# Two attentions of a two-layer stack on Trainium2: masks moved from TensorE to GpSimd selections, and the second attention run in groups of two head pairs

## The chip, the cores and the metric

The kernel runs on one core of one Trainium2 chip. The metric is the device time of one execution in microseconds, the median of three runs. The page and the trace come from one further execution under the hardware profiler.

## What is computed

256 tokens of width 1024 go through six residual blocks: stick-breaking attention, a gated convolutional MLP, forgetting attention, the same kind of MLP, sliding-window attention and a gated recurrence. The change touches the first and the third. Both have 16 heads of width 64.

```python
strict = jnp.arange(Q_BLOCK)[:, None] > jnp.arange(Q_BLOCK)[None, :]
...
        z = jnp.einsum('bhtd,bhsd->bhts', qb, kd)
        log_keep = jnp.where(strict, jax.nn.log_sigmoid(-z), 0.0)
        later = lax.cumsum(log_keep, axis=3, reverse=True) - log_keep
        attn = jnp.where(strict, jnp.exp(jax.nn.log_sigmoid(z) + later), 0.0)
        out = jnp.einsum('bhts,bhsd->bhtd', attn, vd)
...
        logits = (jnp.einsum('bhtd,bhsd->bhts', qb, kb)
                  + fcum[:, :, lo:hi, None] - fcum[:, :, None, :hi])
        causal = (lo + jnp.arange(Q_BLOCK))[:, None] >= jnp.arange(hi)[None, :]
        p = jax.nn.softmax(jnp.where(causal, logits, -jnp.inf), axis=-1)
```

The first two lines of masks (log_keep and attn) belong to the first attention, the last to the second.

## The kernel before, in words

Every engine's program is written out by hand, and semaphores tie them together. All weights pass through one stream of 134 units of 128 x 2048 floats. SyncE loads a unit into one of three `raw` slots. ScalarE copies it to `w_hi` (L528, in the code `split_to`, `split_hi`), VectorE makes `w_lo = raw - w_hi` (L1060), and TensorE multiplies in three products per tile (L1848 to L1850, `product3`). TensorE has always another piece of this stream to do, and the attention steps are put between the pieces.

First attention (`stick`). Heads go in pairs p = 0 to 7, pairs in groups g of two. A group has three units: queries, keys and values. Once keys of the group are there, TensorE does `mask_rows` (L2240: an identity times a matrix of 0 and -1e30, written into the diagonal blocks of four PSUM banks), `outs_group` of the group before (L2276, L2278: probabilities times values) and `logits` (L2249, L2252). ScalarE then makes exp and ln of each pair (`soft`, L737 to L739, semaphore `ln`). VectorE adds the positive part of the logits (`keep`, L1328), splits the softplus values into a rounded and a remaining part (L1333, L1334, semaphore `split`), and TensorE sums them over later keys with a triangular matrix (`later`, L2261, L2262), five pieces of the stream after the logits for the first pair of a group and nine after them for the second. ScalarE takes the exponential (`probs`, L746, semaphore `prob`), which the next group's `outs_group` needs. `LATER = {15: 0, 19: 1, 27: 2, 31: 3, 39: 4, 43: 5}` gives the pieces ahead of which `later` stands; a piece is 12 products.

VectorE's order in a group is: keys, `out_lo` of the group before, `w_lo` of a unit, `keep(2g)`, `w_lo` of a unit, `keep(2g + 1)`, queries of the next group, `w_lo` of a unit.

GpSimd has a long preparation in its queue: constants for the first attention, then, after the first row scales, the masks of all later stages (`mask_causal`, `mask_window`, `sel`, and seven levels of `mask_level`, L417 and L442), six small loads and two larger ones (L466 to L468). Behind these it does nothing in the first attention before `post_scales(0)`.

Second attention (`fox`). Per pair TensorE does forget rows (L2354), causal mask (L2356), logits (L2224), the transposes of the pair before (`turn_probs`, L2201), two pieces, the outputs of the pair before (`outs`, L2213, L2215), two pieces. VectorE takes the row maxima (L1365, L1366), ScalarE exponentials with sums (L786), VectorE normalizes (L1384), ScalarE copies the transposed probabilities (L799).

Of the kernel before, what the change touches and what calls it, by code (L numbers as in the profile page):

```python
# [30 lines left out]
P = 128  # L31
D = 1024
T = 256
# [55 lines left out]
def build(nc, stream, pvec, post_g, x_in, wf, bf, b_in, b_out, sinks, gnorm, pos, out):  # L89
    with ExitStack() as ctx:  # L90
# [27 lines left out]
        mask_stick = sb("mask_stick", [P, 384], BF16)  # L118
# [85 lines left out]
        sz = {n: sem(f"stick_{n}") for n in ("logit", "ln", "split", "later", "prob", "out", "ohi", "olo")}  # L204
# [204 lines left out]
        def _(pool):  # L409
# [12 lines left out]
            nc.gpsimd.memset(mask_stick[:, :], 0.0).then_inc(pool_step, 1)  # L422
            nc.gpsimd.memset(neg_tri[:, :], -1.0).then_inc(pool_step, 1)
            pool.wait_ge(pool_step, 5)
            keep(ident_b[:, :], ALU.not_equal, 1.0, 0, [[-1, P]], 1).then_inc(first_consts, 1)
            for a in (0, 256):
                keep(mask_stick[:, a:a + P], ALU.is_gt, NEG, 0, [[1, P]], -1).then_inc(first_consts, 1)
# [10 lines left out]
            done = 11  # L438
# [47 lines left out]

            post_scales(0)
# [24 lines left out]
        def _(act):  # L512
# [214 lines left out]
            def stick():  # L727
# [13 lines left out]
                def probs(p):  # L741

                    act.wait_ge(s["later"], p + 1)
                    if p >= 2:
                        act.wait_ge(s["out"], p // 2)
                    nc.scalar.activation(st_prob[p % 2], psD[:, 2 * (p % 2):2 * (p % 2) + 2, 0:384], ACT.Exp).then_inc(s["prob"], 1)  # L746
# [46 lines left out]
            def probs_turned(w, p):  # L793

                s = sm[w]
                act.wait_ge(s["turned"], p + 1)
                if p >= 2:
                    act.wait_ge(s["out"], p - 1)
                nc.scalar.activation(pair_pT[w][p % 2], psD[:, 2 * (p % 2):2 * (p % 2) + 2, 0:384], ACT.Copy).then_inc(s["pT"], 1)  # L799

            def fox():
# [3 lines left out]
                def out_hi(p):  # L805

                    act.wait_ge(s["out"], p + 1)
                    nc.scalar.activation(oT_hi[:, p, :], psD[:, 2 * (p % 2), 0:T], ACT.Copy).then_inc(s["ohi"], 1)
# [11 lines left out]
                for p in range(H // 2):  # L820
                    if p:
                        probs_turned(0, p - 1)
                    pair_exps(0, p)
                    split_to(u0 + p + 5)
                    if p:
                        out_hi(p - 1)
                    if p % 2 == 0:
                        values_evac(p // 2)
                probs_turned(0, 7)
                out_hi(7)  # L830
# [56 lines left out]
            act.wait_ge(first_consts, 4)  # L887
# [152 lines left out]
        def _(dve):  # L1040
# [268 lines left out]
            def stick():  # L1309
# [14 lines left out]
                def keep(p):  # L1324
# [3 lines left out]
                    settle(V.scalar_tensor_tensor(part, psD[:, 2 * (p % 2):2 * (p % 2) + 2, 0:384], 0.0, part, ALU.max, ALU.add))  # L1328
# [15 lines left out]
                for g in range(4):  # L1344
                    keys(g)
                    if g:
                        out_lo(g - 1)
                    split_to(u0 + 3 * g + 5)
                    keep(2 * g)
                    if g < 3:  # L1350
                        split_to(u0 + 3 * g + 6)
                    keep(2 * g + 1)
                    if g < 3:
                        queries(g + 1)
                    split_to(u0 + 3 * g + 7)
                    if g == 1:
                        rope_angles()
# [42 lines left out]
            def fox():  # L1400
# [3 lines left out]
                def out_lo(p):  # L1404

                    dve.wait_ge(s["ohi"], p + 1)
                    V.tensor_tensor(oT_lo[:, p, :], psD[:, 2 * (p % 2), 0:T], oT_hi[:, p, :].bitcast(F32), ALU.subtract).then_inc(s["olo"], 1)

                for p in range(H // 2):
                    pair_max(0, p)  # L1410
                    split_to(u0 + p + 4)
                    if p in (1, 3, 5):
                        fox_keys((p + 1) // 2)
                    normalize(0, p)
                    if p:
                        out_lo(p - 1)
                split_to(u0 + 12)
                out_lo(7)
# [424 lines left out]
        def _(pe):  # L1843
# [360 lines left out]
            def outs(w, p):  # L2204
# [3 lines left out]
                if w == 0 and p % 2 == 0:  # L2208
                    pe.wait_ge(chunk_freed_s, S_FREED[E0["fox_kv"] + p + 1])
                o = [psD[DH * r:DH * r + DH, 2 * (p % 2), 0:T] for r in range(2)]  # L2210
                first = [(p // 4 if w else 2 * p + r) * DH for r in range(2)]
# [15 lines left out]
            def stick():  # L2227
# [6 lines left out]
                def mask_rows(g):  # L2234

                    for p in (2 * g, 2 * g + 1):
                        if g:
                            pe.wait_ge(s["prob"], p - 1)
                        for z in logit_banks(p):
                            MM(diagonal(z), ident_b[:, :], diagonal(mask_stick[:, :]), start=True, stop=False, skip_group_check=True)  # L2240

                def logits(g):

                    pe.wait_ge(chunk_freed_v, V_FREED[e0 + 3 * g + 1])
                    for p in (2 * g, 2 * g + 1):
                        zs = logit_banks(p)
                        for r, z in enumerate(zs):
                            rows = slice(DH * r, DH * r + DH)
                            MM(z[:, 0:T], kT[rows, p, 0:P], qT[rows, p, :], start=False, stop=False, skip_group_check=True)  # L2249
# [48 lines left out]
                pe.wait_ge(first_consts, 4)  # L2298
# [32 lines left out]
            def fox():  # L2331
# [10 lines left out]
                def out_ready(p):  # L2342

                    pe.wait_ge(s["olo"], p)

                def logits(p):

                    if p >= 2:
                        out_ready(p - 1)
                    if p % 2 == 0:  # L2350
                        pe.wait_ge(chunk_freed_v, V_FREED[e0 + p])
                    zs = [psD[:, 2 * (p % 2) + r, :] for r in range(2)]
                    for r, z in enumerate(zs):
                        MM(z[:, 0:384], sel_r[:, 2 * p + r, :], neg_f_all, start=True, stop=False, skip_group_check=True)  # L2354
                    for z in zs:
                        MM(diagonal(z), ident_b[:, :], diagonal(mask_causal[:, :]), start=False, stop=False, skip_group_check=True)  # L2356
                    pair_logits(zs, p, p).then_inc(s["logit"], 1)
# [28 lines left out]
                for p in range(7):  # L2386
                    g = p // 2
                    logits(p)
                    if p:
                        turn_probs(0, p - 1)  # L2390
                    if p % 2 == 0:
                        vals(g, 2)
                        vals(g, 3)
                    else:
                        keys(g + 1, 2)
                        keys(g + 1, 3)
                    if p:
                        outs(0, p - 1)
                    if p == 6:
                        break  # L2400
                    if p % 2 == 0:
                        keys(g + 1, 0)
                        keys(g + 1, 1)
                    else:
                        vals(g + 1, 0)
                        vals(g + 1, 1)
                out_ready(2)
                piece(0, 0, (0, 1))
                piece(0, 1, (0, 1))
                logits(7)  # L2410
                turn_probs(0, 6)
                out_ready(4)
                piece(0, 0, (2, 3))
                piece(0, 1, (2, 3)).then_inc(unit_done, 1)
                outs(0, 6)
# [4 lines left out]
                turn_probs(0, 7)  # L2420
                piece(1, 0, (2, 3))
                piece(1, 1, (2, 3)).then_inc(unit_done, 1)
                outs(0, 7)
                out_ready(6)
                for c in range(2):
                    piece(c, 0, (4, 5))
                out_ready(7)
                for c in range(2):
                    piece(c, 0, (6,))
                out_ready(8)  # L2430
# [344 lines left out]
```

## Time and profile before

| | |
|---|---|
| median of 3 runs | 879.39 us (879.27 to 879.51) |
| profiled execution, its own time | 879.21 us |
| its span, first to last instruction | 877.5 us |
| TensorE busy | 864.6 us, 99% |
| VectorE, ScalarE, GpSimd busy | 676.3, 515.6, 50.3 us |
| mean granted TensorE clock | 0.999 |

The span is 1.7 us shorter than the time of the same execution. Busy time counts overlapping instructions once, and a matmul's row runs past the start of the next, so the pace of TensorE is read from the distance between starts.

### The profile page before, as it was taken

How to read it: one execution, taken by the hardware profiler on the slowest of the kernel's cores; microseconds unless marked ns; L12 is line 12 of the kernel's file. 1: busy time of each engine (PE TensorE's matmuls, PEld its weight loads, DVE VectorE, ACT ScalarE, POOL GpSimd, SP SyncE). 2: the span in 40 equal slices, each digit the busy share in tenths (PEclk: the TensorE clock that was granted, in tenths of full speed). 3: DMA queues.
4: the chain of work that ended last, by engine and by line, in shares of the span. 5: the costliest groups of instructions: out<-in, count | busy, mean ns of one | idle time of the engine just before them, and what ended most of it. 6: DMA issues, size and time to landing. Idle time of an engine off the chain costs nothing.

```text
span 877.5 us, 15051 instructions
## 1 busy us (share of the span) xinstructions
PE 864.6 (99%) x5840; PEld 754.4 (86%) x5840; DVE 676.3 (77%) x942; ACT 515.6 (59%) x754; POOL 50.3 (6%) x86
## 2 busy tenths in 40 slices
PE   8999999999999999999999999999999999999997
PEld 8999889888888899888798888888888778998885
DVE  5766469888888986656589888879878877699684
ACT  6655657765655774555486655656736757542452
POOL 3910000000000010000010000000100001000000
PEclk9999999999999999999999999999999999999999
DMA  8553425555455445242456365354353333562321
GB/s 295 205 174 139 145 96 204 204 199 206 170 193 201 154 164 218 103 144 96 145 204 239 145 217 207 151 204 179 110 209 138 104 140 121 189 212 89 133 97 49
DMA packets 21977, 144.64 MB, mean 165 GB/s; under 512 B 2831, under 2 KB 3103, under 8 KB 5280
## 3 DMA queue, kind: packets, MB, share of 16 engines
q1 hardware_dynamic: 20448, 139.47, 44.3%
q0 software_dynamic: 1328, 4.32, 1.5%
q8 instruction: 41, 0.67, 0.3%
q14 instruction: 16, 0.13, 0.0%
q10 hardware_dynamic: 144, 0.04, 0.0%
HBM read 142.78 MB, written 1.05 MB: 164 GB/s over the span
## 4 chain that ended last, share of the span: by engine, by line
PE 88%; DVE 6%; issue 2%; ACT 1%; DMA 1%; POOL 0%; SPq 0%; DVEq 0%; POOLq 0%; ACTq 0%
PE psC L1937 15%; PE psC L1848 12%; PE psC L1849 11%; PE psC L1850 11%; PE psC L1940 8%; PE psD L1848 5%; PE psD L1849 4%; PE psD L1850 4%; PE psC L1967 2%; PE psC L1969 2%; PE psC L1976 2%; PE psD L2224 2%; DVE arena L1257 2%; PE psD L2201 1%; PE psD L2213 1%
## 5 line engine op out<-in xcount | busy, mean ns | idle before, releaser
L1060 DVE TENSOR_TENSOR w_lo<-raw,w_hi 128x2048 fp32r<-128x2048 f32 x125 | 285.8, 2288 | 54.3 <-ACT w_hi L528 53.6
L528 ACT ACTIVATE w_hi<-raw 128x2048 fp32r<-128x2048 f32 x125 | 238.5, 1912 | 71.4 <-PE psC L1850 44.1
L1937 PE MATMUL psC<-xT,w_hi 128*128 128x512 f32 x640 | 200.8, 395 | 0.0
L1940 PEld LDWEIGHTS psC<-xT,w_lo 128*128 128x128 f32 x640 | 120.2, 188 | 28.3
L1940 PE MATMUL psC<-xT,w_lo 128*128 128x256 f32 x640 | 125.7, 278 | 0.0
L1937 PEld LDWEIGHTS psC<-xT,w_hi 128*128 128x128 f32 x640 | 98.6, 189 | 1.2
L1848 PE MATMUL psC<-xT,w_hi 128*128 128x256 f32 x320 | 92.1, 288 | 0.0
L1849 PE MATMUL psC<-xT,w_hi 128*128 128x256 f32 x320 | 90.5, 283 | 0.0
L1850 PE MATMUL psC<-xT,w_lo 128*128 128x256 f32 x320 | 90.5, 283 | 0.0
L1848 PE MATMUL psD<-w_hi,oT_hi 128*128 128x512 f32 x208 | 81.4, 391 | 0.6 <-DVE oT_lo L1271 0.6
L1849 PE MATMUL psD<-w_lo,oT_hi 128*128 128x512 f32 x208 | 81.0, 390 | 0.0
L1850 PE MATMUL psD<-w_hi,oT_lo 128*128 128x512 f32 x208 | 81.0, 389 | 0.0
L1257 DVE SCALAR_TENSOR_TENSOR arena<-arena,pv 128x254 f32<-128x254 f32 (+1 forms) x176 | 75.2, 480 | 5.4 <-DVE arena L1257 1.8
L1848 PE MATMUL psC<-w_hi,xT 128*128 128x256 f32 (+1 forms) x224 | 76.3, 340 | 0.7 <-issue 0.7
L1850 PE MATMUL psC<-w_hi,xT 128*128 128x256 f32 (+1 forms) x224 | 73.7, 329 | 0.0
L1849 PE MATMUL psC<-w_lo,xT 128*128 128x256 f32 (+1 forms) x224 | 73.6, 329 | 0.0
L1848 PEld LDWEIGHTS psC<-xT,w_hi 128*128 128x128 f32 x320 | 61.2, 191 | 1.3 <-issue 1.3
L660 ACT ACTIVATE arena<-arena,pv 128x256 f32<-128x256 f32 x88 | 47.8, 593 | 24.6 <-DVE arena L1247 24.6
L1849 PEld LDWEIGHTS psC<-xT,w_hi 128*128 128x128 f32 x320 | 61.3, 192 | 0.0
L1850 PEld LDWEIGHTS psC<-xT,w_lo 128*128 128x128 f32 x320 | 61.3, 191 | 0.0
L672 ACT ACTIVATE arena<-psC 128x512 f32<-128x512 f32 x40 | 23.9, 597 | 51.4 <-PE psC L1940 51.4
L1848 PEld LDWEIGHTS psC<-w_hi,xT 128*128 128x128 f32 x224 | 42.5, 190 | 5.9 <-issue 1.2
(327 smaller groups left out, 1522.3 us busy)
## 6 DMA issues: line engine op xcount, KB each, us to landing
raw<-stream SPq DMA_DIRECT2D x130, 1024.0 KB, 4.8
gbc<-post_g POOLq DMA_DIRECT2D x6, 512.0 KB, 4.5
h<-x_in SPq DMA_DIRECT2D x2, 512.0 KB, 4.5
raw<-stream SPq DMA_DIRECT2D x4, 256.0 KB, 6.3
out<-h SPq DMA_DIRECT2D x3, 256.0 KB, 2.0
arena<-b_in POOLq DMA_DIRECT2D x1, 640.0 KB, 5.9
out<-h SPq DMA_DIRECT2D x2, 128.0 KB, 2.0
pv<-pvec POOLq DMA_DIRECT2D x1, 176.0 KB, 5.0
```

What stands on the lines that cost most here:

```text
L528: nc.scalar.activation(w_hi[:, slot, :], raw[:, raw_slot, :], ACT.Copy).then_inc(hi_done, 1)
L660: ins = nc.scalar.activation(cv[:, par, g, a, :], xs[:, g, a, :], ACT.Identity, scale=pv[:, bass.ds(at + 2, 1)], bias=pv[:, bass.ds(at + 3 ...
L672: nc.scalar.activation(x_low[:, g], psC[:, at:at + 2, T:2 * T], ACT.Copy).then_inc(f["lower"], 1)
L1060: V.tensor_tensor(w_lo[:, slot, :], raw[:, raw_slot, :], w_hi[:, slot, :].bitcast(F32), ALU.subtract).then_inc(lo_done, 1)
L1257: ins = V.scalar_tensor_tensor(y, xs[:, g, a, 0:T - back], pv[:, bass.ds(at + 2 - back, 1)], y, ALU.mult, ALU.add)
L1848: MM(out, lhs[0], rhs[0], start=start, stop=False, skip_group_check=True)
L1849: MM(out, lhs[0], rhs[1], start=False, stop=False, skip_group_check=True)
L1850: return MM(out, lhs[1], rhs[0], start=False, stop=stop, skip_group_check=True)
L1937: MM(psC[:, up_bank(e, a), :], hi[:, k, a * P:a * P + P], xT[:, kk_, :, :].rearrange("p i t -> p (i t)"), start=(kk_ == 0), stop=False, sk ...
L1940: ins = MM(psC[:, up_bank(e, a), 0:T], lo[:, k, a * P:a * P + P], xT[:, kk_, 0, :], start=False, stop=(kk_ == KT - 1), skip_group_check=True)
L1967: MM(out(a), hi[:, k, a * P:a * P + P], xt[0][:, kk_, :], start=(kk_ == 0 and a % 2 == 0), stop=False, skip_group_check=True)
L1969: MM(out(a), lo[:, k, a * P:a * P + P], xt[0][:, kk_, :], start=False, stop=False, skip_group_check=True)
```

## The change

In the first attention no mask is multiplied in. VectorE's `keep` ends after the addition and signals `kept`. GpSimd sets the diagonal blocks of the softplus values above the diagonal to 0 by two `affine_select` instructions on 128 x 2 x 128 floats (`clear_sums`) and signals `cleared`. VectorE's new step `cut` waits for that and makes the two parts. GpSimd does the same to the exponentials (`clear_probs`) between ScalarE's `probs` and TensorE's `outs_group`. In the second attention the pairs go in groups of two as in the first, with the outputs of a group written to one bank; its masks stay matmuls.

```diff
+            def clear_sums(p):
+                pool.wait_ge(sz["kept"], p + 1)
+                for a in (0, 2 * P):
+                    ins = keep(st_soft[p % 2][:, :, a:a + P], ALU.is_gt, 0.0, 0, [[0, 2], [1, P]], -1)
+                ins.then_inc(sz["cleared"], 1)
+            def clear_probs(p):
+                pool.wait_ge(sz["exp"], p + 1)
+                for a in (0, 2 * P):
+                    ins = keep(st_prob[p % 2][:, :, a:a + P], ALU.is_gt, 0.0, 0, [[0, 2], [1, P]], -1)
+                ins.then_inc(sz["prob"], 1)
+            for g in range(4):
+                clear_sums(2 * g)
+                clear_sums(2 * g + 1)
+                clear_probs(2 * g)
+                clear_probs(2 * g + 1)
             post_scales(0)
...
-                    settle(V.scalar_tensor_tensor(part, psD[:, 2 * (p % 2):2 * (p % 2) + 2, 0:384], 0.0, part, ALU.max, ALU.add))
+                    V.scalar_tensor_tensor(part, psD[:, 2 * (p % 2):2 * (p % 2) + 2, 0:384], 0.0, part, ALU.max, ALU.add).then_inc(s["kept"], 1)
+                def cut(p):
+                    part = st_soft[p % 2]
+                    dve.wait_ge(s["cleared"], p + 1)
...
                     keep(2 * g)
                     if g < 3:
                         split_to(u0 + 3 * g + 6)
+                    cut(2 * g)
                     keep(2 * g + 1)
                     if g < 3:
                         queries(g + 1)
+                    cut(2 * g + 1)
                     split_to(u0 + 3 * g + 7)
...
-                        mask_rows(g)
                         if g:
                             outs_group(g - 1)
                         logits(g)
...
+                for g in range(4):
+                    forget_rows(g)
+                    if g:
+                        outs_group(g - 1)
+                    logits(g)
+                    vals(g, 2)
+                    vals(g, 3)
+                    if g == 3:
                         break
+                    for i in range(4):
+                        keys(g + 1, i)
+                    turn_probs(0, 2 * g)
+                    turn_probs(0, 2 * g + 1)
+                    vals(g + 1, 0)
+                    vals(g + 1, 1)
+                out_ready(3)
```

VectorE in the first group of the first attention, before: addition, the two parts, then `w_lo` of unit 5, then the second pair.

```order
L1328 SCALAR_TENSOR_TENSOR arena<-psD,arena 128x768 [waits stick_ln]
L1333 CAST oT_hi<-arena 128x768 [waits dve_step]
L1334 TENSOR_TENSOR oT_lo<-arena,oT_hi 128x768 [waits dve_step]
L1060 TENSOR_TENSOR w_lo<-raw,w_hi 128x2048 [waits hi_done]
L1328 SCALAR_TENSOR_TENSOR arena<-psD,arena 128x768 [waits stick_ln]
```

The same place after the change:

```order
L1343 SCALAR_TENSOR_TENSOR arena<-psD,arena 128x768 [waits stick_ln]
L1075 TENSOR_TENSOR w_lo<-raw,w_hi 128x2048 [waits hi_done]
L1353 CAST oT_hi<-arena 128x768 [waits stick_cleared]
L1354 TENSOR_TENSOR oT_lo<-arena,oT_hi 128x768 [waits dve_step]
L1343 SCALAR_TENSOR_TENSOR arena<-psD,arena 128x768 [waits stick_ln]
L1331 SCALAR_TENSOR_TENSOR qT<-psC,scale_row 128x512 [waits unit_done]
L1353 CAST oT_hi<-arena 128x768 [waits stick_later,stick_cleared]
```

The two parts of the first pair now stand behind a `w_lo` and behind a wait for GpSimd. This holds in groups 0, 1 and 2.

GpSimd after the change, at the end of its preparation (`mask_level` is the masks of the last block, `wf` to `pvec` are loads):

```order
L416 AFFINE_SELECT mask_level<-mask_level 128x64
L462 DMA arena<-wf 128x8x16 x2
L462 DMA bf_sb<-bf 16x1 x2
L462 DMA sink_bc<-sinks 128x16
L462 DMA gn_bc<-gnorm 128x128
L463 DMA gbc<-post_g 128x1024
L464 DMA pv<-pvec 128x352
L416 AFFINE_SELECT arena<-arena 128x2x128 [waits stick_kept]
L416 AFFINE_SELECT arena<-arena 128x2x128
L416 AFFINE_SELECT arena<-arena 128x2x128 [waits stick_kept]
```

Before, nothing of the first attention stood behind the loads; now its 32 selections do.

TensorE at a pair of the second attention, before (transposes of the pair before directly behind the logits):

```order
L2354 MATMUL psD<-oT_lo,oT_hi 128x384 x2
L2356 MATMUL psD<-mask_causal,ident_b 128x2x128 x2
L2224 MATMUL psD<-kT,qT 128x128 x2
L2224 MATMUL psD<-kT,qT 128x256 x2
L2201 MATMUL psD<-ident,arena 128x128 x6
```

TensorE at a group of two pairs, after:

```order
L2372 MATMUL psD<-oT_lo,oT_hi 128x384 x4
L2375 MATMUL psD<-mask_causal,ident_b 128x2x128 x4
L2394 MATMUL psC<-arena,vt 64x256 x2
L2396 MATMUL psC<-arena,vt 64x128 x2
L2394 MATMUL psC<-arena,vt 64x256 x2
L2396 MATMUL psC<-arena,vt 64x128 x2
L2248 MATMUL psD<-kT,qT 128x128 x2
L2248 MATMUL psD<-kT,qT 128x256 x2
L2248 MATMUL psD<-kT,qT 128x128 x2
L2248 MATMUL psD<-kT,qT 128x256 x2
```

The outputs of the group before now stand between masks and logits, and the transposes come six pieces later, twelve in a row.

## Rows read from the trace of the kernel before

**Rows 1.** The page: engines' busy time, and the chain that ended last, by engine

```profile
PE 864.6 (99%) x5840; PEld 754.4 (86%) x5840; DVE 676.3 (77%) x942; ACT 515.6 (59%) x754; POOL 50.3 (6%) x86
...
PE 88%; DVE 6%; issue 2%; ACT 1%; DMA 1%; POOL 0%; SPq 0%; DVEq 0%; POOLq 0%; ACTq 0%
```

**Rows 2.** Timeline, TensorE, first attention: start, duration (us), instructions

```profile
24.11 0.28 PE L1850 MATMUL psC<-w_hi,xT 128*128 128x256 f32 x1
24.23 0.61 PE L2240 MATMUL psD<-mask_stick,ident_b 128*128 128x256 bf16 x4
24.77 0.70 PE L2249 MATMUL psD<-qT,kT 64*128 64x256 f32 x4
...
33.57 0.33 PE L2261 MATMUL psD<-oT_hi,neg_tri_r 128*128 128x384 f32 x1
```

**Rows 3.** Timeline, GpSimd: its preparation

```profile
3.27 0.30 POOL L417 TENSOR_SCALAR_AFFINE_SELECT neg_tri<-neg_tri 128x128 f32<-128x128 f32 x1
...
28.84 2.01 POOL L417 TENSOR_SCALAR_AFFINE_SELECT arena<-arena 128x2048 f32<-128x2048 f32 x1
30.92 10.33 POOL L417 TENSOR_SCALAR_AFFINE_SELECT mask_level<-mask_level 128x64 int8<-128x64 int8 x14
...
45.87 0.54 POOL L468 DMA_DIRECT2D pv<-pvec  x1
```

**Rows 4.** Timeline, GpSimd: two single ones of the fourteen selections

```profile
33.51 2.28 POOL L417 TENSOR_SCALAR_AFFINE_SELECT mask_level<-mask_level 128x64 int8<-128x64 int8 x1
...
35.86 0.66 POOL L417 TENSOR_SCALAR_AFFINE_SELECT mask_level<-mask_level 128x64 int8<-128x64 int8 x1
```

**Rows 5.** Timeline, VectorE, while GpSimd prepares

```profile
29.34 1.92 DVE L1333 CAST oT_hi<-arena 128x768 fp32r<-128x768 f32 x1
...
33.34 2.36 DVE L1060 TENSOR_TENSOR w_lo<-raw,w_hi 128x2048 fp32r<-128x2048 f32 x1 [1.08 <-ACT w_hi L528]
```

**Rows 6.** Timelines, ScalarE, VectorE and TensorE, second group of the first attention

```profile
53.07 0.96 DVE L1334 TENSOR_TENSOR oT_lo<-arena,oT_hi 128x768 fp32r<-128x768 f32 x1
...
54.52 1.91 ACT L528 ACTIVATE w_hi<-raw 128x2048 fp32r<-128x2048 f32 x1
...
56.46 2.29 DVE L1060 TENSOR_TENSOR w_lo<-raw,w_hi 128x2048 fp32r<-128x2048 f32 x1 [2.44 <-ACT w_hi L528]
...
59.66 0.56 DVE L1333 CAST oT_hi<-arena 128x768 fp32r<-128x768 f32 x1
60.25 0.96 DVE L1334 TENSOR_TENSOR oT_lo<-arena,oT_hi 128x768 fp32r<-128x768 f32 x1
...
56.72 0.33 PE L2261 MATMUL psD<-oT_hi,neg_tri_r 128*128 128x384 f32 x1
```

**Rows 7.** Timeline, TensorE, outputs of two pairs in the first attention, and the next

```profile
46.46 0.65 PE L2276 MATMUL psC<-arena,vt 128*64 128x256 f32 x4
...
47.91 0.70 PE L2249 MATMUL psD<-qT,kT 64*128 64x256 f32 x4
```

**Rows 8.** Timeline, TensorE at one pair of the second attention, and VectorE's normalization of it

```profile
367.14 0.52 PE L2354 MATMUL psD<-oT_lo,oT_hi 128*128 128x384 f32 x2
367.50 0.39 PE L2356 MATMUL psD<-mask_causal,ident_b 128*128 128x256 bf16 x2
367.82 0.93 PE L2224 MATMUL psD<-kT,qT 64*128 64x128 f32 x8
368.68 0.87 PE L2201 MATMUL psD<-ident,arena 128*128 128x128 f32 x6
369.31 0.36 PE L1848 MATMUL psC<-w_hi,xT 128*128 128x256 f32 x1
...
376.13 0.52 PE L2354 MATMUL psD<-oT_lo,oT_hi 128*128 128x384 f32 x2
...
372.34 1.03 DVE L1384 TENSOR_TENSOR arena<-arena,rsum 128x256 f32<-128x256 f32 x2
```

**Rows 9.** Timeline, TensorE, the first instructions of the kernel

```profile
1.60 3.35 PE L1856 MATMUL psD<-ident 128*128 128x128 f32 x14 [1.60 <-POOL ident L412]
```

More of the change, by code:

```diff
@@ L202, in build @@
         h_new = sem("h_new")
-        sz = {n: sem(f"stick_{n}") for n in ("logit", "ln", "split", "later", "prob", "out", "ohi", "olo")}
+        sz = {n: sem(f"stick_{n}") for n in ("logit", "ln", "kept", "cleared", "split", "later", "exp", "prob", "out", "ohi", "olo")}
         sm = [{n: sem(f"{s}_{n}") for n in ("logit", "max", "exp", "norm", "turned", "pT", "out", "gated", "ohi", "olo")}
@@ L797, in probs_turned @@
                 if p >= 2:
[L798 removed]
+                    act.wait_ge(s["out"], p - 1 if w else p // 2)
                 nc.scalar.activation(pair_pT[w][p % 2], psD[:, 2 * (p % 2):2 * (p % 2) + 2, 0:384], ACT.Copy).then_inc(s["pT"], 1)
@@ L2207, in outs @@
                 pe.wait_ge(s["pT"], p + 1)
-                if w == 0 and p % 2 == 0:
-                    pe.wait_ge(chunk_freed_s, S_FREED[E0["fox_kv"] + p + 1])
                 o = [psD[DH * r:DH * r + DH, 2 * (p % 2), 0:T] for r in range(2)]
-                first = [(p // 4 if w else 2 * p + r) * DH for r in range(2)]
+                first = [(p // 4) * DH for r in range(2)]
                 for r in range(2):
@@ L2340, in vals, with out_ready @@
                     tokens_piece(e0 + 2 * g + 1, u0 + 2 * g + 1, part)
[L2342 to L2357, printed above, removed]
+                def out_ready(g):
+                    pe.wait_ge(s["olo"], g)
@@ new lines, in logits, with outs_group @@
+                def logits(g):
+                    pe.wait_ge(chunk_freed_v, V_FREED[e0 + 2 * g])
+                    for p in (2 * g, 2 * g + 1):
+                        pair_logits(logit_banks(p), p, p).then_inc(s["logit"], 1)
+                def outs_group(g):
+                    pe.wait_ge(s["pT"], 2 * g + 2)
+                    pe.wait_ge(chunk_freed_s, S_FREED[e0 + 2 * g + 1])
+                    if g == 2:
+                        out_ready(1)
+                    for i in range(2):
+                        p, cols = 2 * g + i, group_out(g)[:, i * T:i * T + T]
+                        o = [cols[DH * r:DH * r + DH] for r in range(2)]
+                        first = [(2 * p + r) * DH for r in range(2)]
+                        for r in range(2):
+                            MM(o[r], vt[:, 0, first[r]:first[r] + DH], pair_pT[0][i][:, r, 0:T], start=(i == 0), stop=False, skip_group_check=True)
+                        for r in range(2):
+                            ins = MM(o[r][:, P:T], vt[:, 1, first[r]:first[r] + DH], pair_pT[0][i][:, r, T:384], start=False, stop=True,
+                                     skip_group_check=True)
+                    ins.then_inc(s["out"], 1)
```

125 lines of the change are left out of this document (53 added, 72 removed).

## The prediction

> **What bounds the kernel now.** I read the page first: TensorE is busy 864.6 of 877.5 us and the chain that ended last runs 88% through it [rows 1]. So there is almost no slack on TensorE: whatever it no longer has to issue is gained, and whatever it has to wait for is lost, because nothing later is slack enough to give it back. Then TensorE's timeline, where starts matter and not durations: products of the stream start every 0.12 us, and the mask matmuls hold the queue from 24.23 to 24.77, after which the logits start [rows 2]. Last, the timelines of the engines that TensorE will now wait for. GpSimd is at 6% over the whole span, but that average hides where it is busy: its preparation is an unbroken queue from before 28.84 until 45.87 + 0.54 = 46.4 us [rows 3]. TensorE wants the first softplus parts at 33.57 [rows 2]. The change puts the selections that they need behind that preparation.
>
> **Step 1, mask matmuls gone.** Four mask matmuls take 0.54 us [rows 2], two take 0.32 [rows 8]: 0.11 each, and 0.10 for the change to another tile shape, which stays, since the logits or outputs that come next have such a shape too. Four groups at 0.43: -1.7 us. Bounds: 1.7, and 2.2 if the change of shape went too.
>
> **Step 2, the first group waits for GpSimd.** The added work: two selections of 256 columns. One of 128 columns took 0.30 us and one of 2048 took 2.01 [rows 3]; on the line between them 256 columns are 0.41 us, two are 0.8. With 0.1 us for a semaphore and the two parts, which take 60.25 + 0.96 - 59.66 = 1.55 us [rows 6], TensorE can go on 2.45 us after GpSimd is free. When is that? 46.4 if its preparation runs as now. But it will run faster. A selection of `mask_level` took 2.28 us where one took 0.66, and the long one lies beside a `w_lo` on VectorE from 33.34 to 35.70 [rows 4, 5]; and a CAST took 1.92 us beside a long selection, against 0.56 elsewhere [rows 3, 5, 6]. The two engines hold each other up. Of the VectorE work beside the fourteen selections, the `w_lo` at 33.34 stays, while the second part of pair 0, both parts of pair 1 and the next `w_lo` now come after the wait: 0.96 + 0.56 + 0.96 + 2.29 = 4.8 us of it are gone [rows 6]. They held up GpSimd for at most that, and at least nothing; I take 3.3, since the short selections had got through between some of them. GpSimd is free at 43.1, TensorE goes on at 45.55. It is there at 33.57 - 0.43 = 33.14. Cost +12.4 us, with bounds 10.9 and 15.7. Who waits behind: VectorE stands at `cut(0)`, and behind it pair 1, the next queries and the next `w_lo`; TensorE at the triangular sums, and behind them the stream. The loads at the end of the preparation are needed only by later stages. After this wait pair 1 is not late: its sums come four pieces (5.8 us) after those of pair 0, and one piece, queries and parts fill about 4.
>
> **Step 3, the second and third group wait for the reordered `w_lo`.** Before, both parts of the first pair stood ahead of the `w_lo` of a unit; now they stand behind it, as the order of VectorE shows. That `w_lo` can't be early: it waits for ScalarE's copy, which comes after six activations and the values and runs from 54.52 to 56.43, so it runs from 56.46 to 58.75 [rows 6]. With the parts' 1.55 us the sums can start at 60.3. TensorE wants them at 56.72 [rows 6]: +3.6 us, and the same in group 2, +7.2 together. GpSimd's selection of that pair is long done, beside ScalarE's copy. In group 0 the same delay lies inside step 2, and group 3 has no `w_lo` there. Bounds 3.4 to 3.7 each.
>
> **Step 4, the selections on exponentials** cost nothing: they start about 2 us after the sums of the group's second pair and need 0.8, and the outputs come three pieces (4.3 us) after these sums. Without that cover, or if a `w_lo` of 2.29 us fell on them, TensorE would wait up to 0.8 us more per group; it is an end of the range.
>
> **Step 5, the second attention in groups.** A pair now takes 376.13 - 367.14 = 8.99 us for 48 stream products at 0.12 (5.76), so 3.23 us for attention [rows 8], 6.46 for two. After, from the same starts: forget rows 4 x 0.18 = 0.72; four masks 0.54; outputs of two pairs 47.91 - 46.46 = 1.45 [rows 7]; logits 2 x 0.86 - 0.11 = 1.61; twelve transposes 0.63 + 0.54 = 1.17; the returns to the stream 0.2. That is 5.69, a gain of 0.77 per group. Nothing is removed: the gain is the changes of tile shape, of which there are fewer. Four groups: -3.0 us, bounds 2 and 4. Is a new wait made? The normalization ends at 373.37, 4.7 us after its logits at 368.68 [rows 8]; for the second pair of a group add another maximum (an estimate of 1.1, since the 1.03 us of the normalization go over the same values), another normalization (1.2 with its reciprocal) and a group's remainder (0.6): 7.6 us. The transposes come six pieces after the logits, 8.6 us. Cover 1.0 us, so nothing; without it the lack is paid four times.
>
> **Step 6, TensorE's clock.** The granted clock reads 0.999 over the whole span and shows no fall. But the kernel's first fourteen passes took 3.35 us, 0.24 each, where six equal ones take 0.63, 0.105 each [rows 8, 9]: after idleness TensorE ran at half pace or below for 3.3 us. If this comes back after the wait of step 2, half of 3.3 us is lost: +1.7, bounds 0 and 3.3. After the waits of 3.6 us I take nothing.
> The Trainium skill (TensorE: Matmul & The Clock Gate, Part 1, What's actually happening) says that the idle state is the 1.2 GHz one and activity releases it; this agrees with the slow start here, and no row of this trace shows it after a wait in the middle.
>
> **Sum.** -1.7 + 12.4 + 7.2 - 3.0 + 1.7 = +16.6 us. The profiled execution took 879.21, so 895.8; its median is 0.2 higher: 896.0 us.
>
> **The rivals.**
> *A, GpSimd is not freed.* The selections keep their pace because their own patterns are slow, not VectorE. For: the patterns are cut up finely. Against: the pair of 2.28 and 0.66. The wait is 15.7: 899.3. One in ten.
> *B, low clock after all three waits.* Each of 3.6 us loses 1.7 too: 899.4. For: the slow start [rows 9]; against: no longer wait than about 1 us exists in the trace, so it says nothing.
> The same page's rule, that an idle array falls back, would make this case if waits of 3.6 us are enough; whether they are, no run here shows yet. One in eight.
> *C, smaller waits.* GpSimd gains the whole 4.8 us and the clock does not fall: 16.6 - 1.5 - 1.7 = 13.4, so 892.8. One in eight.
> *D, all hidden, the other side.* Who reads only the margin in the second group sees the parts ready 2.7 us ahead of TensorE (53.07 + 0.96 against 56.72 [rows 6]) and the selections' 0.9 us fit in. Then only steps 1 and 5 count: 879.4 - 4.7 = 874.7, faster. It decides from a first selection that starts at about 30.7 and from parts ahead of the `w_lo`. Both are excluded by order and rows [rows 3, 6]: even with GpSimd free at once, three waits of 3.6 us are 6 us more than the gains. Two in a hundred, for a wrong reading of the queues.
> *E, the second attention makes a wait* in place of its gain: the normalization misses its 1.0 us of cover by 1 us in four groups. Then +4 instead of nothing: 900. Five in a hundred.
> A page's rule bears on this too. The Trainium skill (GPSIMD Engine Reference, 8. Key points) says that GpSimd shares its SBUF interfaces with VectorE and contends with instructions that have two SBUF inputs; the rows on 2.28 and 0.66 us agree. By it the selections on exponentials may be held by a `w_lo`, as in step 4.
>
> **How the numbers follow.** The forecast has 58 in a hundred, A 10, B 12, C 12, D 2, E 5, anything else 1. The range 890 to 902 takes in A, B, C and E and leaves out D and A together with B. A change within 0.2% (1.8 us) is what a measurement can't tell. Faster 0.02, same 0.01, slower 0.97.
>
> **What would show it.** A gap in TensorE of 11 to 16 us ahead of the first triangular sums, that ends 1.6 us after GpSimd's second selection; GpSimd's fourteen selections in about 7 us and its loads ending near 43. Two gaps of 3.6 us ahead of the sums of pairs 2 and 4, each behind a `w_lo`, and none at pairs 1, 3, 5, 6 and 7. In the second attention no wait before the transposes, and a stage 3 us shorter. Slow products after the first gap. I am wrong if the preparation is much shorter in GpSimd's real time than in its rows, or if the stage of the second attention waits for exponentials.

## The result, and the profile after

The changed kernel takes **900.12 us** (median of 4 runs, 899.70 to 900.73), the kernel before 879.45 us (median of 4, 879.27 to 879.51). The ratio is 1.0236, with a 95% interval of 1.0223 to 1.0248: slower by 20.7 us. The profiled execution took 899.7 us with a span of 898.0, against 879.21 and 877.5 before, so the trace has 20.5 us to explain.

The page of the changed kernel: engines' busy time, the granted TensorE clock in tenths over 40 slices of 22.5 us, and the chain that ended last, by engine.

```profile
PE 866.1 (96%) x5824; PEld 760.3 (85%) x5824; DVE 673.4 (75%) x938; ACT 514.7 (57%) x750; POOL 58.9 (7%) x115
...
PEclk9788999999999999999999999999999999999999
...
PE 82%; DVE 7%; ACT 3%; issue 3%; POOL 3%; DMA 1%; POOLq 0%; DVEq 0%; SPq 0%; ACTq 0%
```

Against [rows 1], TensorE's share falls from 99% to 96% and GpSimd appears in the chain. TensorE is busy *longer* than before, although 16 of its matmuls are gone: the 7 and 8 in slices 2 to 4 say why. Some of its work ran at a lower clock (the digits take in idle time too).

The list of what TensorE waited for, after the change (total, times, longest, in us):

```profile
PE psD L2279 <- DVE oT_lo L1354: 19.1, 3, 12.3
```

Nearly all the new waiting is in one place, the triangular sums, and VectorE's second part ends it three times. (The first logits wait 0.23 us for keys besides.) For the first of the three, the timelines of GpSimd, VectorE and TensorE (start, duration, and in brackets the idle time before and what ended it):

```profile
31.49 6.69 POOL L416 TENSOR_SCALAR_AFFINE_SELECT mask_level<-mask_level 128x64 int8<-128x64 int8 x14
...
43.35 0.78 POOL L416 TENSOR_SCALAR_AFFINE_SELECT arena<-arena 128x256 f32<-128x256 f32 x2
...
33.05 2.29 DVE L1075 TENSOR_TENSOR w_lo<-raw,w_hi 128x2048 fp32r<-128x2048 f32 x1 [4.03 <-ACT w_hi L543]
44.16 0.56 DVE L1353 CAST oT_hi<-arena 128x768 fp32r<-128x768 f32 x1 [8.82 <-POOL arena L416]
44.76 0.96 DVE L1354 TENSOR_TENSOR oT_lo<-arena,oT_hi 128x768 fp32r<-128x768 f32 x1
...
45.77 0.69 PE L2279 MATMUL psD<-oT_hi,neg_tri_r 128*128 128x384 f32 x1 [12.31 <-DVE oT_lo L1354]
```

Read it from the bottom: TensorE stood still for 12.31 us until VectorE's second part was done, VectorE stood still for 8.82 us until GpSimd's selections were done, and these began in the moment in which GpSimd's preparation ended. The fourteen `mask_level` selections take 6.69 us, where they took 10.33 [rows 3].

The 12.31 us are counted from the end of the last matmul's row. By starts the delay is a little longer. In the kernel before, the first pair's sums start 8.80 us after the logits (24.77 and 33.57 [rows 2]); here the logits start at 24.50, so TensorE comes to the sums at 33.30 and starts them 12.47 us late.

The second wait, group 1. VectorE and TensorE:

```profile
69.97 2.29 DVE L1075 TENSOR_TENSOR w_lo<-raw,w_hi 128x2048 fp32r<-128x2048 f32 x1 [4.02 <-ACT w_hi L543]
72.18 0.56 DVE L1353 CAST oT_hi<-arena 128x768 fp32r<-128x768 f32 x1
72.77 0.96 DVE L1354 TENSOR_TENSOR oT_lo<-arena,oT_hi 128x768 fp32r<-128x768 f32 x1
...
73.79 0.69 PE L2279 MATMUL psD<-oT_hi,neg_tri_r 128*128 128x384 f32 x1 [3.40 <-DVE oT_lo L1354]
```

Here nobody waits for GpSimd, whose two selections of this pair are done at 66.8. VectorE is idle for 4 us in front of a `w_lo` that waits for ScalarE, and the two parts, whose data are long there, stand in line behind it. Group 2 looks the same. By starts both sums are 3.57 us late (their logits start at 61.42 and 90.62, the sums at 73.79 and 102.99). The three delays are 19.6 us.

The granted clock in stretches behind the three waits (TensorE's busy time with its instructions, clock, share and rate of the DMA):

```profile
45.50:48.00 2.50, 2.23 (x9) 0.50 0.18 73
48.00:50.00 2.00, 2.00 (x14) 0.64 0.00 0
50.00:52.00 2.00, 2.00 (x19) 1.00 0.00 0
74.00:76.00 2.00, 2.00 (x9) 0.50 0.92 365
76.00:78.00 2.00, 2.00 (x11) 0.50 0.27 111
78.00:80.00 2.00, 2.00 (x11) 0.50 0.00 0
80.00:82.00 2.00, 2.00 (x18) 0.96 0.05 12
...
103.00:105.00 2.00, 2.00 (x11) 0.76 0.81 324
105.00:107.00 2.00, 2.00 (x12) 0.50 0.35 147
107.00:109.00 2.00, 2.00 (x17) 0.88 0.00 0
```

A share of 0.50 is 1.2 GHz, 1.00 is 2.4 GHz. The counts are of matmuls whose rows touch a stretch. By TensorE's timeline, products of the stream start every 0.21 us at 0.50 (76.30, 76.51, 76.72) and every 0.12 us at 1.00.

What this costs is read from starts. From the sums of a group's first pair to those of its second it was 6.90 us in the kernel before (33.57 to 40.47, and the same in the next two groups). Here it is 8.66, 9.84 and 8.51 us (45.77 to 54.43, 73.79 to 83.63, 102.99 to 111.50), so 1.8, 2.9 and 1.6 us are lost, 6.3 us in all. The expectations below were written with another count of the same loss, the length of each stretch times one minus its clock: 2.0, 3.1 and 1.7, or 6.8 us. That is somewhat too much, since the distance of products went from 0.12 to 0.21 us and not to twice 0.12; they set it beside the waits as counted from the rows' ends, 19.1 us, which is too little by as much.

The Trainium skill (TensorE: Matmul & The Clock Gate, Part 1, What's actually happening) says that the default state is throttled and that activity releases it. The trace agrees: the clock reads 0.50 behind each wait and returns to 1.00 while TensorE works. Behind the third wait it still reads 1.00 from 103 to 104 us and falls only then.

In the second attention, TensorE at the second group (compare [rows 8] for a pair before):

```profile
390.66 0.86 PE L2372 MATMUL psD<-oT_lo,oT_hi 128*128 128x384 f32 x4
...
391.90 0.65 PE L2394 MATMUL psC<-arena,vt 128*64 128x256 f32 x4
...
393.36 1.58 PE L2248 MATMUL psD<-kT,qT 64*128 64x128 f32 x16
403.61 1.47 PE L2227 MATMUL psD<-ident,arena 128*128 128x128 f32 x12
```

No row of this stage has a wait in brackets. The next group starts at 407.79, so a group takes 17.13 us where two pairs took 17.98. From the first forget row to the end of the attention it was 350.76 to 425.03, 74.27 us, and is 375.00 to 445.92, 70.92 us: 3.35 less, and some 0.4 less behind it, which no row here explains.

The account by starts: sums late +19.6, low clock +6.3, second attention -3.35, behind it -0.4. The second attention starts 24.24 us later than before, 1.7 less than 19.6 + 6.3; this is what is left for the mask matmuls, -1.7. Together +20.45, of 20.5.

### The profile page after: what moved, and what is told of

Same layout as the page of the kernel before. It is cut to its first block, busy times and chain, and to the rows that moved or that the text cites. A ratio compares the mean times of both kernels' runs of the same rounds, so it can differ in the third digit from the quotient of the medians.

```text
span 898.0 us, 15035 instructions
## 1 busy us (share of the span) xinstructions
PE 866.1 (96%) x5824; PEld 760.3 (85%) x5824; DVE 673.4 (75%) x938; ACT 514.7 (57%) x750; POOL 58.9 (7%) x115
## 4 chain that ended last, share of the span: by engine, by line
PE 82%; DVE 7%; ACT 3%; issue 3%; POOL 3%; DMA 1%; POOLq 0%; DVEq 0%; SPq 0%; ACTq 0%
PE psC L1963 15%; PE psC L1874 10%; PE psC L1875 10%; PE psC L1876 10%; PE psC L1966 7%; PE psD L1874 4%; PE psD L1876 4%; PE psD L1875 4%; PE psC L1993 2%; PE psC L1995 2%; PE psC L2002 2%; DVE arena L1272 1%; PE psD L2248 1%; PE psD L2227 1%; PE psD L2279 1%
## 5 line engine op out<-in xcount | busy, mean ns | idle before, releaser
L1963 PEld LDWEIGHTS psC<-xT,w_hi 128*128 128x128 f32 x640 | 98.6, 189 | 1.2
L1874 PE MATMUL psC<-xT,w_hi 128*128 128x256 f32 x320 | 93.7, 293 | 0.0
L1875 PE MATMUL psC<-xT,w_hi 128*128 128x256 f32 x320 | 92.2, 288 | 0.0
L1874 PEld LDWEIGHTS psC<-xT,w_hi 128*128 128x128 f32 x320 | 63.4, 198 | 1.0 <-issue 1.0
L1875 PEld LDWEIGHTS psC<-xT,w_hi 128*128 128x128 f32 x320 | 63.3, 198 | 0.0
L675 ACT ACTIVATE arena<-arena,pv 128x256 f32<-128x256 f32 x88 | 47.8, 593 | 24.5 <-DVE arena L1262 24.5
```

The source lines that it names most:

```text
L675: ins = nc.scalar.activation(cv[:, par, g, a, :], xs[:, g, a, :], ACT.Identity, scale=pv[:, bass.ds(at + 2, 1)], bias=pv[:, bass.ds(at + 3 ...
L1874: MM(out, lhs[0], rhs[0], start=start, stop=False, skip_group_check=True)
L1875: MM(out, lhs[0], rhs[1], start=False, stop=False, skip_group_check=True)
L1963: MM(psC[:, up_bank(e, a), :], hi[:, k, a * P:a * P + P], xT[:, kk_, :, :].rearrange("p i t -> p (i t)"), start=(kk_ == 0), stop=False, sk ...
```

## The experiments

### VectorE's order alone

```diff
                     keep(2 * g)
+                    cut(2 * g)
                     if g < 3:
                         split_to(u0 + 3 * g + 6)
-                    cut(2 * g)
                     keep(2 * g + 1)
```

> The changed kernel with the VectorE order alone reordered (the parts of a group's first pair ahead of the w_lo). My theory: the waits of 3.4 us at pairs 2 and 4 go, with the low clock behind them (3.1 and 1.7 us by the granted clock of the stretches), the first wait stays at about 12 us since GpSimd is still busy; now the w_lo of unit 5 is behind it too and may cost 0.5 us more: 900.1 - 6.8 - 4.8 + 0.5 = 889.0 us. Rival (the w_lo is not what the parts waited for in groups 1 and 2, but GpSimd's selection): these waits stay above 2 us, and the time is above 896 us.

Measured: **886.73 us** (4 runs, ratio to before 1.0085, 1.0070 to 1.0101), 13.4 us less than the changed kernel. The waits of 3.4 us are gone, and one is left:

```profile
PE psD L2279 <- DVE oT_lo L1354: 10.2, 1, 10.2
```

That settles what groups 1 and 2 waited for: the place in VectorE's queue, not GpSimd. The time is 2.3 us better than expected, and GpSimd's timeline of this kernel shows where most of this comes from:

```profile
31.30 4.57 POOL L416 TENSOR_SCALAR_AFFINE_SELECT mask_level<-mask_level 128x64 int8<-128x64 int8 x14
...
41.03 0.78 POOL L416 TENSOR_SCALAR_AFFINE_SELECT arena<-arena 128x256 f32<-128x256 f32 x2
```

The `w_lo` of 2.29 us at 33.05 now comes behind the wait, no longer beside the fourteen selections, and they take 4.57 us instead of 6.69. So GpSimd is free at 41.03 instead of 43.35. That `w_lo` had held GpSimd up for 2.1 us, nearly its own length. The low clock behind the wait that is left cost more than in the changed kernel, 2.6 us against 1.8 (sums at 43.44 and 52.98).

### GpSimd's order alone

The masks of the later stages are made behind the first attention's selections, after the next row scales, instead of ahead of them. The instructions are the same.

```diff
-            nc.gpsimd.memset(mask_causal[:, :], 0.0).then_inc(pool_step, 1)
...
+            pool.wait_ge(pool_step, 6)
             for dst, src in ((wf_sb[:, :, 0:H], wf)
...
             for i in range(1, 4):
                 pre_scales(i)
                 next_gain(i)
+                if i == 1:
+                    late_masks()
```

> The changed kernel with GpSimd alone reordered (the selections of the first attention ahead of the masks of later stages, which are made at about 158 us). My theory: the first wait shrinks from 12.3 to about 3.6 us, since the w_lo that starts at 33.05 is still ahead of the parts, and the waits at pairs 2 and 4 stay 3.4 us; the low clock stays behind all three: 900.1 - 8.7 = 891.4 us, down to 889.4 if the shorter first wait leaves no low clock behind it. Rival (the first wait was made by something other than GpSimd's queue, as the loads or VectorE): it stays above 8 us, and the time is above 896 us.

Measured: **893.90 us** (4 runs, ratio 1.0164, 1.0149 to 1.0180). I wrote 158 us for the place of the masks, from the changed kernel's trace; here they began at 149 us. The waits of TensorE in this kernel:

```profile
PE psD L2284 <- DVE oT_lo L1359: 10.2, 3, 3.4
PE psD L1879 <- DVE oT_lo L1291: 2.2, 3, 1.7
...
PE psD L1920 <- DVE scale_diag L1163: 0.8, 1, 0.8
```

The first wait is 3.4 us like the other two, so it was GpSimd's queue that made it 12.3. New are the longest wait of the second line, 1.7 us (the kernel before has two of at most 0.3 us there), and the third line, both in the MLP behind the attention. They cost 2.5 us, as much as the time is above the expected 891.4.

### Both orders

> The changed kernel with two reorderings: on VectorE the two parts of a group's first pair stand ahead of the w_lo of the unit instead of behind it, and on GpSimd the selections of the first attention stand ahead of the masks of later stages, which are made at about 158 us instead. My theory (the 24.2 us lost in the first attention are the three waits of TensorE, 19.1 us, and the low clock behind them, 6.8 us, less 1.7 us for the mask matmuls): no wait ahead of the triangular sums, granted clock 1.00 throughout, time 900.1 - 19.1 - 6.8 = 874.2 us, about 5 us faster than the kernel before. Rival (the selections themselves take too long, or hold up VectorE): waits of 0.5 to 2 us stay at the sums of pairs 0, 2 and 4, and the time is 877 to 883 us.

Measured: **877.46 us** (11 runs, 877.09 to 877.67; ratio 0.9978, 0.9969 to 0.9987). No wait is left at the triangular sums, and the clock reads 0.999 over the span. But it is 3.3 us above the expectation, and the rival's waits at the sums of pairs 0, 2 and 4 aren't there either. TensorE does wait at the same two places as in the last kernel, 0.8 and 1.64 us. What ended these waits are instructions of VectorE behind others that have become long. VectorE in the kernel before, at the row scales of the first MLP and at its first convolution:

```profile
135.25 0.47 DVE L1143 TENSOR_SCALAR scale_diag<-ident,st 128x128 f32<-128x128 f32 x2
...
143.24 3.49 DVE L1257 SCALAR_TENSOR_TENSOR arena<-arena,pv 128x255 f32<-128x255 f32 x8 [0.57 <-ACT arena L660]
```

The same in the kernel with both orders, where the masks began at 133 us, with GpSimd beside it and TensorE's second wait behind it:

```profile
134.20 2.40 DVE L1163 TENSOR_SCALAR scale_diag<-ident,st 128x128 f32<-128x128 f32 x2
...
143.37 5.88 DVE L1277 SCALAR_TENSOR_TENSOR arena<-arena,pv 128x255 f32<-128x255 f32 x8 [0.57 <-ACT arena L680]
...
133.72 1.83 POOL L476 MEMSET arena<- 128x2048 f32 x1
...
142.20 4.16 POOL L416 TENSOR_SCALAR_AFFINE_SELECT arena<-arena 128x2048 f32<-128x2048 f32 x2
...
153.13 0.47 PE L1879 MATMUL psD<-w_hi,oT_hi 128*128 128x512 f32 x1 [1.64 <-DVE oT_lo L1291]
```

The preparation had been moved from a place where TensorE waited for GpSimd to one where it waits for VectorE, and VectorE is held up by it: its rows of two and of eight instructions are 1.9 and 2.4 us longer.

### Both orders, and the masks another 95 us later

```diff
             def late_masks():
+                pool.wait_ge(unit_done, 34)
                 nc.gpsimd.memset(mask_causal[:, :], 0.0).then_inc(pool_step, 1)
```

> The kernel with both reorderings, and the masks of later stages made not at 133 us but some 100 us later, once unit 34 is done, in the middle of the first MLP. The version with them at 133 us had no wait in the first attention and took 877.46 us, 3.3 more than my 874.2; its trace shows VectorE instructions of 0.47 and 3.49 us stretched to 2.40 and 5.88 beside GpSimd's selections, and two waits of TensorE behind them, 0.8 and 1.64 us. My theory: these 2.4 us go, since the later place has spare time on VectorE: 877.5 - 2.4 = 875.1 us (874.2 if nothing else is lost). Rival (VectorE has no spare time there either, it is stretched as before and TensorE waits in another place): 877 us or more. Rival (the 3.3 us are not these waits): 877.5 unchanged although they are gone.

Measured: **874.57 us** (5 runs, 874.34 to 874.78; ratio 0.9944, 0.9930 to 0.9957). This version beats both kernels: 4.9 us under the kernel before, 25.6 under the changed one. It is 2.9 us under the last one, where the two waits make 2.4; the rest isn't assigned to any row. The masks are now made from 227.56 us on, and the fourteen selections take longer than in any other kernel here, while nobody waits for them. VectorE is held up at this place too (two convolution instructions take 2.61 us, in the kernel before 0.87), but no wait of TensorE follows:

```profile
227.56 0.42 POOL L475 MEMSET mask_causal<- 128x384 bf16 x1 [94.75 <-PE psC L1972]
...
238.28 11.71 POOL L416 TENSOR_SCALAR_AFFINE_SELECT mask_level<-mask_level 128x64 int8<-128x64 int8 x14
```

### The selections done twice

In the version just told, GpSimd makes each of the 32 selections a second time before it signals.

```diff
+                for a in (0, 2 * P):
+                    keep(st_soft[p % 2][:, :, a:a + P], ALU.is_gt, 0.0, 0, [[0, 2], [1, P]], -1).then_inc(twice, 1)
+                cleared[0] += 2
+                pool.wait_ge(twice, cleared[0])
                 for a in (0, 2 * P):
                     ins = keep(st_soft[p % 2][:, :, a:a + P], ALU.is_gt, 0.0, 0, [[0, 2], [1, P]], -1)
```

> The same with every selection of the first attention done twice, the second time on its own result, so that GpSimd needs about 0.9 to 1.2 us more for each pair. My theory (the selections lie in spare time: the parts of a group's first pair are ready 1.8 us before TensorE wants them): nothing, within 0.3% of the version with single selections, 875.1 us. Rival (the selections are on the path, or hold up VectorE): 32 selections more at 0.39 us, up to 4 x 1 us for the first pairs and as much for the others: 879 to 887 us.

Measured: **875.93 us** (5 runs, 875.54 to 875.99), 1.4 us more than single. It is within the 0.3% that I had allowed, but the two sets of runs don't overlap, and the trace has one wait more, at the outputs of the last group. (A wait for `w_hi` elsewhere is 1.2 us instead of 0.5; it lies between 0.2 and 1.2 us in the kernels here, so nothing is put down to it.) GpSimd, VectorE and TensorE there:

```profile
106.40 5.68 POOL L417 TENSOR_SCALAR_AFFINE_SELECT arena<-arena 128x256 f32<-128x256 f32 x8 [3.16 <-ACT arena L778]
...
109.32 2.50 DVE L1092 TENSOR_TENSOR w_lo<-raw,w_hi 128x2048 fp32r<-128x2048 f32 x1 [2.29 <-ACT w_hi L560]
...
112.14 0.65 PE L2311 MATMUL psD<-arena,vt 128*64 128x256 f32 x4 [1.31 <-POOL arena L417]
```

Eight selections at 0.39 us are 3.1 us; here they take 5.68, since a `w_lo` of 2.50 us falls on them. Single selections are through at 108.4 in the version before this one, ahead of that `w_lo`, and TensorE wants them at 110.80. So single selections lie in spare time at all eight pairs, and at this place it is 2.4 us, which a `w_lo` that comes at the wrong time can take nearly whole.

### Matmuls without use in the waits

These two test the clock alone. Ahead of the sums of pairs 0, 2 and 4 of the changed kernel stand matmuls whose results nobody reads.

```diff
+                        for _ in range({0: 80, 2: 22, 4: 22}.get(p, 0)):
+                            MM(psC[:, 3 if p == 4 else 1, 0:P], neg_tri_r[:, :], neg_tri_r[:, :], start=True, stop=True, skip_group_check=True)
                         later(p)
```

> The changed kernel with matmuls whose results nobody reads in the three waits of TensorE: 80 of 128 x 128 ahead of the sums of pair 0, 22 ahead of pair 2, 22 ahead of pair 4 (at 0.14 us each 11.4 and 3.1 us, so they fit into the waits of 12.3 and 3.4 us). Everything the kernel computes is computed as before. My theory (6.8 us of the loss in the first attention are products at the low clock behind the waits): the granted clock stays at 1.00 behind the waits, the sums start at the same times, and the time falls by 6.8 to 893.3 us. Rival (the excess over the waits is something else, such as late w_hi and w_lo or slow copies): the time stays at 900 us, or rises if the added matmuls reach past the waits.

Measured: **899.11 us** (4 runs, 896.34 to 901.78), which tells nothing by itself. I had taken 0.14 us for such a matmul; they took 0.113, and left part of each wait uncovered. TensorE at the first two:

```profile
33.92 9.04 PE L2327 MATMUL psC<-neg_tri_r 128*128 128x128 f32 x80
46.29 0.69 PE L2279 MATMUL psD<-oT_hi,neg_tri_r 128*128 128x384 f32 x1 [3.32 <-DVE oT_lo L1354]
...
71.67 2.57 PE L2327 MATMUL psC<-neg_tri_r 128*128 128x128 f32 x22
75.23 0.45 PE L2279 MATMUL psD<-oT_hi,neg_tri_r 128*128 128x384 f32 x1 [0.99 <-DVE oT_lo L1354]
```

And the granted clock behind the second:

```profile
74.00:76.00 2.00, 1.01 (x8) 0.99 0.58 123
76.00:78.00 2.00, 2.00 (x10) 0.50 0.95 401
```

The clock fell all the same, even where only 0.99 us of idleness was left. So the experiment had missed its condition. The next one has 112, 32 and 32 of them, with nothing else changed.

> The changed kernel with matmuls whose results nobody reads in the waits, now 112, 32 and 32 (at 0.113 and 0.117 us 12.7, 3.7 and 3.7 us, which covers the waits of 12.3, 3.4 and 3.4 us whole). With 80, 22 and 22 there were still 3.3, 1.0 and 1.0 us of idleness ahead of the sums, the granted clock fell after each of the three, and the time stayed at 899 us. Everything the kernel computes is computed as before. My theory (what costs 6.8 us is the clock behind idleness just ahead of the sums): the clock stays at 1.00, and with up to 0.4 us of overshoot for each of three waits the time is 900.1 - 6.8 + 0.5 = 893.8 us. Rival (these matmuls keep no clock, or the excess is something else): 898 us or more.

Measured: **893.77 us** (4 runs, 893.64 to 894.38; ratio 1.0164, 1.0149 to 1.0180), 6.35 us less than the changed kernel. By TensorE's timeline the three sums start 12.45, 3.56 and 3.56 us after TensorE has come to them, as late as without the added matmuls (12.47, 3.57, 3.57). The clock stays up behind all three waits:

```profile
45.50:48.00 2.50, 2.50 (x22) 1.00 0.08 28
...
74.00:76.00 2.00, 2.00 (x19) 1.00 0.41 168
76.00:78.00 2.00, 2.00 (x19) 1.00 0.02 4
...
102.00:104.00 2.00, 2.00 (x19) 1.00 0.04 8
```

So the added matmuls don't reach past the waits, though 0.5 us had been allowed for that, and the low clock cost what the time fell by, 6.35 us. The starts gave 6.3.

### Each half of the change alone

> The kernel before with the second attention alone changed to groups of two pairs; the first attention with its mask matmuls as before. My theory (the gain is the changes of tile shape, and it does not depend on the first attention): the stage is 3.4 us shorter as in the trace of the changed kernel and 0.4 us behind it: 879.3 - 3.7 = 875.6 us. Rival (part of the 3.4 us comes from the first attention's change or from the place in the stream): 877 to 879 us.

Measured: **875.83 us** (5 runs, 875.49 to 876.22; ratio 0.9957, 0.9943 to 0.9971), -3.7 us. By its trace the stage takes 70.92 us (351.42 to 422.34), as in the changed kernel.

> The changed kernel with the second attention as it was before, so that the first attention's change stands alone. My theory (the two halves of the change add up: three waits of 19.1 us, 6.8 us at the low clock, less 1.7 us for the mask matmuls): 879.4 + 24.2 = 903.6 us. Rival (the second half did not gain its 3.7 us in the changed kernel, or lost them elsewhere): 900 us.

Measured: **903.83 us** (4 runs, 903.18 to 904.28; ratio 1.0280, 1.0264 to 1.0296), 24.5 us above the kernel before of these runs. Its list of waits has the same three, 19.1 us.

The halves add up: 24.5 - 3.7 = 20.8, against 20.7 together.

> The kernel with both reorderings and the later masks (874.57 us), with the second attention as it was before. What is left is the worth of the mask matmuls of the first attention. My theory, step 1 of the prediction: 879.5 - 1.7 = 877.8 us. Rival (their place also cost a change of tile shape): 877.3 us or less. Rival (GpSimd's 9 us of masks made in the MLP, or its selections, cost something that the whole hides): 878.5 us or more.

Measured: **878.12 us** (11 runs, 877.69 to 878.64; ratio 0.9986, 0.9977 to 0.9995), -1.2 us with an interval of -0.4 to -2.0. The interval holds the 1.7. Where some tenths of it may be lost is seen in the waits of this kernel: the logits of the first group wait for their keys:

```profile
PE psD L2271 <- DVE kT L1343: 0.5, 1, 0.5
```

The kernel before has no wait there, since its mask matmuls come first. In the kernels without them the wait is between nothing and 0.5 us, by when VectorE gets to the keys. 1.7 less 0.5 is the 1.2 measured. In the next groups the whole term is gained: the sums of groups 0 and 1 are 23.15 us apart in the kernel before (33.57 and 56.72 [rows 2, 6]) and 22.70 in the one with both orders (33.88 and 56.58).

## Why the prediction was right, and where its sizes were off

The sign, the places and the number of the waits were right. The time lies in the range and 4.1 us above the value: step 6 was 4.6 us too small, and step 5 gave back 0.7. The time alone would not tell the rivals apart: A at 899.3, B at 899.4 and E at 900 all lie within 0.9 us of it, and only the traces decide. That the range reached as far as a low clock at all three waits is owed to the room left for the rivals, not to the sum.

**Step 1, masks, -1.7 us.** Measured -1.2 (-0.4 to -2.0). Right within what the runs can tell; the 0.43 per group is found in groups 1 and 2 (0.45), and the step did not see that in the first group the masks can stand over a wait for keys.

**Step 2, the first wait, +12.4 us.** It was 12.47, counted by starts as the step does. Its parts fit too: GpSimd free at 43.35 (43.1 predicted), TensorE on its way 2.42 us later (2.45), two selections in 0.78 us (0.8). That VectorE's work holds up GpSimd was the disputed step, with rival A against it. The fourteen selections lost 3.64 us of their length in the changed kernel, and 2.12 us more where the remaining `w_lo` was moved. The whole preparation ended 3.06 us earlier (3.3 taken), since it came to the fourteen 0.57 us later. Rival A is out. That GpSimd's queue makes the wait is shown by its reordering, which cut it to 3.4 us.

**Step 3, reordered `w_lo`, +7.2 us.** Measured by starts 3.57 twice, 7.1; shown by VectorE's reordering, in which both waits vanish.

**Step 4, selections on exponentials, 0.** Right: no wait in the changed kernel. The doubled selections show how much room there was, and that the danger named there, a `w_lo` that falls on them, is real.

**Step 5, second attention, -3.0 us.** Measured -3.7: 3.35 in the stage (0.85 for a full group where 0.77 was worked out) and some tenths behind it that no term had. The cover of the normalization, 1.0 us in my sum, was wider: the first group's second one ends at 384.07 by VectorE's timeline, and its transposes come at 386.48. Rival E is out. That the gain is the changes of tile shape is argued from starts; no run varies them alone.

**Step 6, low clock, +1.7 us after the first wait, nothing after the others.** This is the term that was mis-sized: 6.3 us, or 6.35 by the run that kept the clock up. For the first wait 1.7 was right (1.8 measured). What failed is "After the waits of 3.6 us I take nothing", which had no row for it: 2.9 and 1.6 us were lost there, of the size of the 1.8 us behind the wait of 12 us. The source of the 1.7 is weak as well, since over the slow passes at the kernel's start the granted clock reads 1.00 in the trace; that those are the same thing isn't shown, and the 1.7 may be luck. The loss at all three waits was rival B's mechanism, which I gave one chance in eight. That it is the clock, and not late weights behind the waits, is shown by the matmuls without use: they brought back 6.35 us and left the three delays as they were.

Rival C is out, since the clock did fall. Rival D's end came true by another way: its 874.7 is what the kernel takes, 874.57, once all three waits are removed by the two orders and the masks are made later.

## What to carry to other kernels

An engine that is idle over the span can be the worst place for new work: what counts is what stands in its queue when the first piece is wanted, and what the other engines' queues put ahead of the piece that waits for it. In the first attention two changes of order, with the same instructions, made the difference between +24 and -1 us. Price each wait of TensorE with the slow stretch behind it (here 1.6 to 2.9 us, for waits of 3.4 us and more), and when preparation is moved out of the way, look at what the other engines do at the new place: GpSimd's work is not free for VectorE.

## What the runs showed of the hardware that I had not expected

**The clock behind waits.** A wait of 3.4 us costs as much clock as one of 12.3 (2.9 and 1.6 us against 1.8). How short a wait may be isn't settled here, and its length is not all: behind 0.99 us of idleness that followed 22 of the added matmuls the clock fell to 0.50, while in the kernel with both orders it read 1.00 behind a wait of 1.64 us that followed the common work of the stream. These are the stretches around that wait:

```profile
152.00:154.00 2.00, 0.87 (x4) 1.00 0.43 61
154.00:156.00 2.00, 2.00 (x11) 1.00 0.81 344
```

**VectorE and GpSimd hold each other up for whole instructions.** One `w_lo` of 2.29 us lengthened GpSimd's row by 2.12 us. In the other direction, two small VectorE instructions with one tensor and a column of scalars went from 0.47 to 2.40 us beside a clearing of 128 x 2048 floats (1.83 us), and eight of the convolution from 3.49 to 5.88. The Trainium skill (SBUF — State Buffer, SBUF: two separate sides) says that a pair of ports is shared by the two engines as an exclusive lock, held for the whole instruction, where VectorE's instruction is in a two-port mode or has two inputs in SBUF while GpSimd's reads SBUF. `w_lo` beside the selections is such a case, and the 2.12 of 2.29 us agree with it. Which forms of instruction take part I haven't tested one by one.
